# Other slots, load order and steps for the adaLN rows that VectorE sums in a streaming-encoder layer

## The diff under test

Three things change together. Jobs 2 and 3 take six slots (2 to 7) in turn instead of eight, and the first eight VectorE units take slots 0 and 1 in turn. GpSimd issues the units 0 to 11 between the pairs of jobs 2 and 3 and around the first pair of job 4, where before it issued units 0 to 3 behind job 3's last pair. VectorE sums the units at other steps: seven within steps 19 to 34, where there were none; 21 instead of 24 within steps 42 to 65; 55 instead of 50 by the end of step 83; and 14 instead of 15 within steps 100 to 115. All 80 are done by step 115, before by step 114. No unit, byte or product is added or taken away.

```diff
--- before.py
+++ after.py
@@ -74,12 +74,13 @@
 PAIR_AT = (0, 3, 6, 9, 12, 15, 18, 21)
 P_SUMS = 24
 AQ_BANK, AK_BANK, RV_BANKS, RG_BANKS, RET_BANK = (0, 1, 2, 4), 3, (5, 6, 3, 4), (7, 3, 5, 6), 4
+FRONT_SLOTS, DVE_FIRST = 6, 8
 ADA_BANK, FIRST_BANKS = (None, 7, 3, 7, 7), (7, 3)
 
 
-UNIT_STEPS = (range(38, 55), range(55, 66), (66, 66, 67, 67, 68, 69, 70),
-              (72, 72, 73, 74, 75, 76, 77, 77, 78, 79, 79, 80, 81, 82, 83), (84, 85, 86, 87, 87, 88), range(91, 100),
-              range(100, 111), range(111, 115))
+UNIT_STEPS = ((19, 20, 23, 24), (31, 32, 34), (38, 39, 39, 40, 41, 41), range(42, 48), (49, 51, 53, 54), range(55, 66), (66, 66, 67, 67, 68, 69),
+              (72, 72, 73, 74, 75, 76, 77, 77, 78, 79, 79, 80, 81, 82, 83), (84, 87, 87, 88), range(91, 98),
+              (100, 101, 102, 103, 104, 105, 107, 108, 109), (111, 112, 113, 114, 115))
 AHEAD_6 = range(16, 38)
 UNITS = [step for group in UNIT_STEPS for step in group]
 
@@ -280,11 +281,11 @@
             if job < 2:
                 return k % (2 * RING)
             if job < JOB_SH2:
-                return k % (2 * RING)
+                return 2 + (KT * (job - 2) + k) % FRONT_SLOTS
             if job == JOB_SH2:
                 return PE_SLOTS[k % 2]
             n = rows_before(job) + k
-            return n % RING
+            return n % 2 if n < DVE_FIRST else n % RING
 
         def ada_of_slot(slot):
             return ada_raw[:, slot, :] if slot < RING else ada_more[slot - RING]
@@ -294,11 +295,14 @@
             if job < 2:
                 return 16 * (2 * job + k // 8 + 1)
             if job < JOB_SH2:
-                return 16 * (2 * job + k // (2 * RING) + 1)
+                return 16 * (4 + (KT * (job - 2) + k) // FRONT_SLOTS + 1)
             if job == JOB_SH2:
-                return 16 * (2 * JOB_SH2 * (1 - k % 2) + k // 2 + 1)
+                return 16 * ((4 + 2 * KT // FRONT_SLOTS) * (1 - k % 2) + k // 2 + 1)
             n = rows_before(job) + k
-            return 16 * (2 * JOB_SH2 + n // RING + 1)
+            if n < DVE_FIRST:
+                return 16 * (4 + n // 2 + 1)
+            before = 4 + DVE_FIRST // 2 if n % RING < 2 else 4 + 2 * KT // FRONT_SLOTS + 1
+            return 16 * (before + (n - DVE_FIRST) // RING + 1)
 
         def summed(job, part=1):
 
@@ -559,15 +563,19 @@
                 if job == JOB_SH2 and n == 0:
                     pool.wait_ge(hlo_ready, KT)
                 else:
-                    pool.wait_ge(ada_pe, PAIRS * job + n - (0 if job == JOB_SH2 else 3))
+                    pool.wait_ge(ada_pe, PAIRS * job + n - (0 if job == JOB_SH2 else 2))
                 for k in (2 * n, 2 * n + 1):
                     load_unit(job, k, ada_slot(job, k))
 
             def dve_unit(n):
 
                 job, k = JOB_DVE + n // KT, n % KT
-                if n < RING:
-                    pool.wait_ge(ada_pe, PAIRS * JOB_SH2 - RING + n // 2 + 1)
+                if n < 2:
+                    pool.wait_ge(ada_pe, PAIRS + 5)
+                elif n < DVE_FIRST + 2:
+                    pool.wait_ge(ada_acc, n - 1)
+                elif n < DVE_FIRST + RING:
+                    pool.wait_ge(ada_pe, PAIRS * JOB_SH2)
                 else:
                     pool.wait_ge(ada_acc, n - RING + 1)
                 load_unit(job, k, ada_slot(job, k))
@@ -597,21 +605,29 @@
             next_acc(3)
             for n in range(3):
                 pair_units(2, n)
+            dve_unit(0)
+            dve_unit(1)
             next_acc(4)
             for n in range(3, PAIRS):
                 pair_units(2, n)
+            dve_unit(2)
+            dve_unit(3)
             for n in range(3):
                 pair_units(3, n)
             next_acc(5)
             for n in range(3, PAIRS):
                 pair_units(3, n)
-            for n in range(RING):
-                dve_unit(n)
+                if n in (3, 5, 6, 7):
+                    dve_unit({3: 4, 5: 5, 6: 6, 7: 7}[n])
+            dve_unit(8)
+            dve_unit(9)
             pair_units(JOB_SH2, 0)
+            dve_unit(10)
+            dve_unit(11)
             next_acc(6)
-            for n in range(RING, 3 * KT):
+            for n in range(12, 3 * KT):
                 for pair in range(1, PAIRS):
-                    if UNITS[n - RING] < STEP_P0 + PAIR_AT[pair] <= UNITS[n - RING + 1]:
+                    if UNITS[n - RING - 1] < STEP_P0 + PAIR_AT[pair] <= UNITS[n - RING]:
                         pair_units(JOB_SH2, pair)
                 dve_unit(n)
             next_acc(7)
```

## What the kernel has to compute

```python
c_act = jax.nn.silu(c)
mod = c_act @ w_ada[l] + b_ada[l]                 # 2048 -> 6 x 2048
sh1, sc1, gt1, sh2, sc2, gt2 = jnp.split(mod, N_MOD, axis=-1)
h = modulate(rms_norm(x, g_mix[l]), sh1, sc1)
proj = h @ w_in[l] + b_in[l]                      # 2048 -> 5376
rq, rk, rv, rg, aq, ak, av = jnp.split(proj, split_at, axis=-1)
mix = jnp.concatenate([retention(rq, rk, rv, rg), window_sink_attention(aq, ak, av, sinks[l])], axis=-1) @ w_out[l]
x = x + gt1[:, None, :] * mix
h = modulate(rms_norm(x, g_ffn[l]), sh2, sc2)
x = x + gt2[:, None, :] * conv_glu(h, w_up[l], w_conv[l], b_conv[l], w_down[l])
f_shift, f_scale = jnp.split(c_act @ w_final_ada + b_final_ada, 2, axis=-1)
return modulate(rms_norm(x, g_final), f_shift, f_scale)
```

## The kernel as it stood

| | |
|---|---|
| median of 3 executions | 1213.31 us (1210.83 to 1214.22) |
| profiled execution: time, span | 1214.22 us, 1212.5 us |
| PE busy | 1176.8 us (97%) |
| DVE busy | 899.0 us (74%) |
| ACT busy | 656.3 us (54%) |
| DMA | 342.73 MB, mean 283 GB/s |
| chain that ended last | PE 83%, DMA 6%, DVE 5%, issue 2% |

### Its profile

One profiled execution on the slowest core, in us unless ns is written; L12 is line 12 of the kernel. 1 busy time (PEld: TensorE's weight loads), 2 busy tenths in 40 slices (PEclk: granted clock), 3 DMA queues, 4 the chain that ended last, 5 costly groups with the idle time before them and its releaser, 6 DMA issues.

```text
span 1212.5 us, 19607 instructions
## 1 busy us (share of the span) xinstructions
PE 1176.8 (97%) x6800; PEld 986.4 (81%) x6800; DVE 899.0 (74%) x1111; ACT 656.3 (54%) x947; POOL 179.6 (15%) x307
## 2 busy tenths in 40 slices
PE   5999999999999999999999999999999999999995
PEld 3777898777888778888888888888888877888784
DVE  2444568998789887887887887877655666897886
ACT  5433344642754448565565665656655555555652
POOL 6342312221211110010111011000000000120101
PEclk9999999998999999999999999999999999999998
DMA  8999989998879984888888878885565557897841
GB/s 300 376 388 390 371 303 382 371 396 302 311 277 364 358 285 158 299 284 281 284 285 276 289 271 289 278 282 185 182 199 176 196 185 280 294 351 253 310 176 69
DMA packets 167478, 342.73 MB, mean 283 GB/s; under 512 B 10266, under 2 KB 103552, under 8 KB 166784
## 3 DMA queue, kind: packets, MB, share of 16 engines
q1 hardware_dynamic: 129072, 206.13, 49.1%
q0 software_dynamic: 37536, 134.30, 29.8%
q10 hardware_dynamic: 816, 1.58, 0.3%
HBM read 339.87 MB, written 2.10 MB: 282 GB/s over the span
## 4 chain that ended last, share of the span: by engine, by line
PE 83%; DMA 6%; DVE 5%; issue 2%; ACT 1%; POOL 1%; DVEq 0%; SPq 0%; ACTq 0%; POOLq 0%
PE ps L1559 27%; PE ps L1564 14%; PE ps L1535 13%; PE ps L1537 12%; PE ps L1536 12%; DMA ada_raw<-in_w_ada 3%; DVE acc L1009 2%; DMA raw<-in_w_in 2%; DMA arena<-in_w_ada 2%; PE ps L1664 2%; DVE wlo L999 1%; DVE xb L1333 1%; ACT whi L643 1%; PE ps L1611 0%; PE ps L1841 0%
## 5 line engine op out<-in xcount | busy, mean ns | idle before, releaser
L650 ACT ACTIVATE whi<-raw 128x1024 fp32r<-128x1024 f32 x256 | 271.6, 1062 | 286.4 <-PE ps L1564 180.6
L1004 DVE TENSOR_TENSOR wlo<-raw,whi 128x1024 fp32r<-128x1024 f32 x256 | 311.8, 1222 | 104.0 <-ACT whi L650 104.0
L1559 PE MATMUL ps<-hh,whi 128*128 128x512 f32 x1408 | 354.0, 393 | 0.0
L1559 PEld LDWEIGHTS ps<-hh,whi 128*128 128x128 f32 x1408 | 254.0, 189 | 45.9 <-issue 0.4
L1535 PE MATMUL ps<-whi,hh 128*128 128x512 f32 x608 | 243.1, 400 | 2.7 <-DVE wlo L999 1.4
L1537 PE MATMUL ps<-whi,hh 128*128 128x512 f32 x608 | 237.9, 391 | 0.0
L1536 PE MATMUL ps<-wlo,hh 128*128 128x512 f32 x608 | 237.7, 391 | 0.0
L643 ACT ACTIVATE whi<-raw 128x1024 fp32r<-128x1024 f32 x124 | 130.7, 1059 | 189.7 <-PE ps L1537 140.3
L1009 DVE SCALAR_TENSOR_TENSOR acc<-ada_raw,c_act,acc 128x1024 f32<-128x1024 f32 (+1 forms) x176 | 225.1, 1279 | 5.7 <-DMA ada_raw<-in_w_ada 5.0
L1564 PEld LDWEIGHTS ps<-hh,wlo 128*128 128x128 f32 x1408 | 192.1, 190 | 13.7
L999 DVE TENSOR_TENSOR wlo<-raw,whi 128x1024 fp32r<-128x1024 f32 x124 | 151.1, 1220 | 64.6 <-ACT whi L643 64.4
(11 more groups left out here) (161 smaller groups left out, 816.9 us busy)
## 6 DMA issues: line engine op xcount, KB each, us to landing
raw<-in_w_up SPq DMA_DIRECT2D x176, 512.0 KB, 4.4
ada_raw<-in_w_ada POOLq DMA_DIRECT2D x144, 512.0 KB, 7.2
raw<-in_w_down SPq DMA_DIRECT2D x44, 1024.0 KB, 6.5
ada_raw<-in_w_final_ada POOLq DMA_DIRECT2D x64, 512.0 KB, 5.3
raw<-in_w_in SPq DMA_DIRECT2D x52, 512.0 KB, 10.4
arena<-in_w_ada POOLq DMA_DIRECT2D x48, 512.0 KB, 9.1
raw<-in_w_in SPq DMA_DIRECT2D x16, 1024.0 KB, 8.8
raw<-in_w_out SPq DMA_DIRECT2D x16, 1024.0 KB, 8.1
```

The lines of the kernel that those rows point to most:

```text
L650: nc.scalar.activation(whi[:, i % RING, :], raw_of(step0 + i), ACT.Copy).then_inc(hi_ready, 1)
L1004: nc.vector.tensor_tensor(wlo[:, i % RING, :], raw_of(step0 + i), whi[:, i % RING, :], ALU.subtract).then_inc(lo_ready, 1)
L1559: nc.tensor.matmul(bank_of(m), whi[:, slot, tile(m, j)], hh[:, k0 + j, :, :].rearrange("p i s -> p (i s)"), start=start and j == 0, stop=F ...
```

## Expected

Transfers were taken to set the pace up to about 160 us and VectorE around 265 us. The terms -3 - 1 - 1.5 + 1.7 = -3.8 us gave 1209.5 us, between 1204 and 1216.

## Timing with the edit

Run time went up by 0.75%.

The changed kernel takes 1220.34 us (median of 6 executions, 1217.33 to 1222.56) against 1210.95 us (6 executions) of the kernel before on the same chip: a ratio of 1.0075, 95% interval 1.0053 to 1.0096. It is slower by 9.4 us, where 1209.5 us was forecast.

The account below looks back on a forecast made before the run.

Parts of the forecast that it names:

- the early units: Units 0 to 3, issued while the queues are full: 1.34 us each, 5.4 us for four, mostly hidden, 1.7 us charged.
- the queues' gap: Stretch behind about 160 us, queues at 211 GB/s: room for 1.8 MB, three to four units, where later units partly land.
- easier queues around 265 us: Later units landing before 200 us ease the full queues around 265 us: 1.5 us gained, an estimate.
- The opposite case: Jobs 2 and 3, six slots: TensorE waits 2 us, all 5.4 us charged, half the gain: 1217 us; slower had chance 0.22.
- Three rows less in steps 42 to 65: Steps 42 to 65, paced by VectorE: 21 rows instead of 24 free 3.84 us, 3 us of it expected at the end.
- One row less in steps 100 to 115: Steps 100 to 115, on the chain beside the residuals: 14 rows instead of 15, worth 1 us.

## Afterwards

### Why the prediction was wrong

The prediction said: 3.8 us faster, 1209.5 us. The kernel became slower by 0.75% (1220.34 against 1210.95 us), outside the range of 1204 to 1216 us.

**The main cause, which the prediction did not have.** GpSimd issues the adaLN loads in program order. The change puts the first eight VectorE units into two slots, so unit 9 waits for the slot of unit 7, until row 7 is summed, and row 7 stands behind step 38. GpSimd stood still for 17.15 us up to 179.86 us, with the first pair of job 4 and units 10 and 11 behind that wait, while the queues carried 206 GB/s. VectorE needed unit 9 one step later, at step 39, and unit 10 at step 40, and wlo steps are 2.33 us apart there; unit 9 took 5.2 us from issue to landing and unit 10 took 9.3 us. VectorE waited 3.16 and 3.25 us with the low parts of the next steps behind it, and TensorE fell from 83 to 50 matmuls between 190 and 200 us. Two changes of one line each show it. With row 7 moved to step 35 the kernel took 1209.76 us (ratio 0.9992 to the kernel before). With that, and one added wait that holds unit 9 until step 38's wlo is written, it took 1220.34 us again (1.0078). The hold-up is worth about 10 us, from 1.8 us below to 8.4 us above the kernel before, which is the whole loss of 9.4 us within the noise.

**How 6.4 us of waiting become 10 us.** The late start cost TensorE 4.7 us up to the first pair of job 4. Then VectorE summed the rows that had piled up one after the other, each freeing a slot, and their loads filled the queues just as the second pair was issued at 203.55 us (382 GB/s between 200 and 210 us, 410 between 210 and 220), with landing times of 11.0 us (median of this pair's units; 4.6 us in the kernel before). TensorE waited again and lost 5.6 us more. With row 7 at step 35 both went, with the issue held both came back. With units 10 and 11 issued ahead of the wait, the kernel took 1216.03 us: the first of these losses fell to 1.1 us and the second stayed at 5.7. With the pairs placed one unit earlier in GpSimd's program, it took 1215.98 us, and the second loss was 2.7 us: that place is a part of it. With twelve of VectorE's sums cut to 8 of 1024 columns, 6.4 us instead of 10.3 were lost up to the second pair, in one execution, so the sums that had piled up have a share too; its 1220.4 us show no gain. How the landing time splits between the burst and the weights' own transfers was not tried apart.

**The step of the prediction that failed.** Its sum had no term for GpSimd's wait for a slot. It costed the early units as bytes (four units while the queues are full, 1.7 us after hiding) and VectorE's rows as time, and took for granted that the later units land before 200 us, "partly in the queues' gap", the stretch around 170 us where the queues carried 211 GB/s. The gap stayed unused (206 GB/s after), since the unit that should have filled it waited for a row behind it; with row 7 at step 35 the queues carried 353 GB/s there. The diff shows this without a chip: unit 9's slot was last held by unit 7, row 7 (the eighth entry of the list) is at step 38, and row 9 is at step 39. The 1.5 us that were credited for easier queues around 265 us did not show either: 408 GB/s between 260 and 270 us instead of 368.

**The opposite case that it named.** With 5.4 us for the early units, 2 us of waits of TensorE for the pairs of jobs 2 and 3, which keep six slots, and half of the gain, it gave 1217 us (its terms add up to 1218). These waits exist, but they are small: 1.4 us around 98 to 101 us. By the starts of wlo, the changed kernel is 5.55 us ahead of the kernel before at step 18 and 1.65 us behind it at step 38. The 1.7 us that the forecast charged for the early units are close to this, but the closeness proves little: the changed kernel and its five variants are the same up to step 34, and their traces lag by 1.5 to 3.6 us there. Neither this term nor the opposite case is where the time was lost.

**The terms of the gain.** Three rows less in steps 42 to 65 were to be worth 3 us; the lag of the changed kernel's wlo behind the same step before shrinks from 12.34 us (step 50) to 10.70 us (step 70), 1.6 us, and only 0.6 us of that by step 65. Another 1.3 us up to step 72 is not shown to come from the change: the granted clock was 0.50 between 290 and 295 us in the trace before, and 0.66 between 300 and 305 us, at the same steps, in that of the changed kernel. One row less in steps 100 to 115 was to be worth 1 us; the lag shrinks by 1.8 us, from 9.26 to 7.46 us, and VectorE's rows have left the chain between 410 and 450 us, where pieces such as the 1.28 us at 410.57 us stood before. It is now this, the chain of the changed kernel:

```profile
412.60 0.59 ACT gate L878
413.22 0.60 ACT gate L878
413.86 0.50 PE ps L1551
414.36 0.23 PE ps L1552
414.59 0.24 PE ps L1553
```

The gains of 3.4 us against 1.65 us in the front leave under 2 us, and the kernel without the hold-up agrees: 0.9992 of the kernel before (0.9974 to 1.0010), so at most some 3 us faster. The forecast gain of 3.8 us was too large even without the hold-up.

**What TensorE's clock adds.** Behind both holes in TensorE's work the granted clock of the changed kernel falls. Windows around them:

```profile
190.00:194.00 4.00, 1.43 (x13) 1.26 (x12) 3.27 (x3) 1.06 (x1) 0.53 (x1) 1.00 1.04 398
194.00:198.00 4.00, 4.00 (x24) 4.00 (x23) 3.90 (x5) 0.06 (x1) 1.06 (x2) 0.57 1.00 376
212.00:216.00 4.00, 1.05 (x4) 0.14 (x4) 3.02 (x10) 0.54 (x1) 0.00 (x0) 0.85 1.03 410
216.00:220.00 4.00, 3.92 (x24) 1.93 (x25) 0.79 (x7) 0.00 (x0) 1.57 (x3) 0.50 1.03 410
```

TensorE was busy for 1.43 of 4 us, then ran 4 us at 0.57; it was busy for 1.05 of 4 us, then ran 4 us at 0.50, which is the lower of its two levels, 1.2 of 2.4 GHz. These two stretches of full work at reduced clock cost 4 x 0.43 + 4 x 0.50 = 3.7 us, an estimate that takes all work in them to go at the clock's pace, of the 10.7 us lost between steps 38 and 50. It fits that the kernel with twelve sums cut short, whose granted clock was 1.00 from 190 to 200 and from 210 to 220 us, lost less there. The Trainium skill, "TensorE: Matmul & The Clock Gate", Part 1, has the same two levels and lays the lower one to a TensorE that was idle. The trace agrees in this, though TensorE was idle for only a part of the time ahead of each fall.

### What to carry to other kernels

When loads move in an in-order queue, write for each load which consumer frees its buffer, at which step, and when its data is wanted, and compare the distance with the landing time in the same stretch (here one step of 2.33 us against 5.2 us for the unit that waited and 9.3 us for the one behind it). One late entry holds everything behind it in that queue, also loads whose buffers have been free for long: two units here could have been issued 15 us earlier. Moving a single sum of 1.28 us by three steps was worth about 10 us.

### What was not expected of the hardware

A load of 0.5 MB took 4.9 to 13.6 us to land between 180 and 210 us in the changed kernel (median 8.6), 7.0 to 10.5 us (median 8.1) in the kernel before, and 6.3 to 9.8 us (median 7.2) with row 7 at step 35, where the loads were issued more evenly. That the landing time hangs on what else is in the queues fits this, but was not tried apart. The Trainium skill, "DMA: Bandwidth & Descriptors", section "Anatomy of one DMA — SWDGE (gpsimd) path", fits 2.0 us plus the bytes over 436 GB/s, an estimate of 3.2 us for 0.52 MB. No load of VectorE's units in these stretches was that fast; the measured times decide. The same section says that the DMA engines do not wait for semaphores, the issuing sequencer does; GpSimd's timeline shows this, with five loads issued behind one wait of 17.15 us.

Executions of one kernel differ by as much as this change is worth: of 25 executions of the kernel before, the slowest took 1216.97 us at a mean granted clock of 0.984 and the fastest 1207.53 us at 0.994. What makes one execution lose more clock than another was not tried.
